# Sums of squares of queries and keys accumulate in the bank of the chunk scores

### Which function is being tuned?

```python
def attn_heads(aq, ak, av, q_g, k_g):
    B, T, _ = aq.shape
    q = rms_norm(aq.reshape(B, T, A_HEADS, A_HEAD_DIM), q_g)
    k = rms_norm(ak.reshape(B, T, A_HEADS, A_HEAD_DIM), k_g)
    v = av.reshape(B, T, A_HEADS, A_HEAD_DIM)
    return q, k, v

def mlstm_chunk(carry, inp):
    ...
    s = jnp.einsum("bthd,bshd->btsh", q, k) * w_intra
    num = jnp.einsum("btsh,bshd->bthd", s, v) + w_state[..., None] * jnp.einsum("bthk,bhkv->bthv", q, C)
    ...
```

### Which lines change?

The product of squares and the block matrix is written to `pS`, the bank of the chunk scores, claimed with `take("S", ...)` in place of the next shared bank from `fill`. ScalarE's logarithm reads `pS`. The bank S is also claimed by `m_dec` (chunk scores, freed by `SW_done`) and by the attention scores (freed by `p_exp`). Matmul shapes, counts and the order of the list stay as they are; the turns of A, B and G after each such product are other ones.

```diff
@@ -762,8 +762,8 @@
                     nm, c4 = a
                     pe.wait_ge(setup_v, "blk64")
                     pe.wait_ge(qsq_done, t, nm, c4)
-                    pb = fill((t, "qkn", nm, c4), rstd_ln, t, nm, c4)
-                    pe.i.matmul(pb[:, 0:NT], lhsT=blk64[:], rhs=qsq2[c4 % 2][:, 0:NT], start=True, stop=True).then_inc(
+                    take("S", rstd_ln, t, nm, c4)
+                    pe.i.matmul(pS[:, 0:NT], lhsT=blk64[:], rhs=qsq2[c4 % 2][:, 0:NT], start=True, stop=True).then_inc(
                         *qkn_full.up(t, nm, c4))
                 elif name == "tm":
                     nm, j = a
@@ -1101,7 +1101,7 @@
                     nm, c4 = a
                     act.wait_ge(qkn_full, t, nm, c4)
                     act.wait_free(rstd_ring.take(qkn_done, t, nm, c4)[1])
-                    act.i.activation(out=rstd[:, 0:NT], in_=BANK[acc_slot[t, "qkn", nm, c4]][:, 0:NT], func=AF.Ln, bias=EPS, scale=1.0 / 64).then_inc(
+                    act.i.activation(out=rstd[:, 0:NT], in_=pS[:, 0:NT], func=AF.Ln, bias=EPS, scale=1.0 / 64).then_inc(
                         *rstd_ln.up(t, nm, c4))
                     act.wait_ge(rstd_ln, t, nm, c4)
                     act.i.activation(out=rstd[:, 0:NT], in_=rstd[:, 0:NT], func=AF.Exp, scale=-0.5).then_inc(
```

### What does the profiler show before the change?

One profiled execution on the slowest core, in us unless ns is written; L12 is line 12 of the kernel. 1 busy time (PEld: TensorE's weight loads), 2 busy tenths in 40 slices (PEclk: granted clock), 3 DMA queues, 4 the chain that ended last, 5 costly groups with the idle time before them and its releaser, 6 DMA issues.

```text
span 1775.3 us, 26893 instructions; the slowest of 8 cores (1761.7 to 1775.3 us)
## 1 busy us (share of the span) xinstructions
PE 1410.7 (79%) x7916; PEld 637.9 (36%) x7916; DVE 997.5 (56%) x1809; ACT 818.5 (46%) x1669; POOL 326.7 (18%) x419
## 2 busy tenths in 40 slices
PE   3766878889888888879676657798889888898787
PEld 1333334334443343334233333334334433343233
DVE  3754945567466834574346325775677456834552
ACT  2482634555455524463224236534555455535440
POOL 1122213111310112102201021023111310121011
PEclk9987989989998989979678859999999998999899
DMA  8885785423461214534453343244513451244314
GB/s 213 182 197 120 144 166 172 161 72 119 143 214 48 96 61 156 178 129 167 140 180 108 120 180 122 72 141 158 177 72 119 149 207 48 96 143 150 142 48 166
DMA packets 59588, 243.07 MB, mean 137 GB/s; under 512 B 7564, under 2 KB 11444, under 8 KB 38712
## 3 DMA queue, kind: packets, MB, share of 16 engines
q1 hardware_dynamic: 55704, 223.45, 37.2%
q0 software_dynamic: 3744, 17.90, 6.6%
HBM read 227.45 MB, written 40.17 MB: 151 GB/s over the span
## 4 chain that ended last, share of the span: by engine, by line
PE 50%; DVE 18%; issue 12%; ACT 9%; DMA 8%; POOL 2%; DVEq 1%; SPq 0%; ACTq 0%; POOLq 0%
PE ps_pA L758 7%; PE ps_pB L758 5%; PE ps_pA L950 5%; DVE sb_cacc L1309 4%; PE ps_pB L950 3%; DMA sb_wbuf<-wscr 3%; PE ps_pX L895 3%; PE ps_pTG L950 3%; PE ps_pTG L977 3%; PE ps_pB L776 2%; PE ps_pA L776 2%; PE ps_pB L977 2%; PE ps_pA L977 2%; DVE sb_qkT L1316 1%; DMA sb_ybuf<-x_p 1%
## 5 line engine op out<-in xcount | busy, mean ns | idle before, releaser
L758 PE MATMUL ps_pA<-sb_hT,sb_wbuf 128*128 128x512 bf16 (+1 forms) x928 | 223.0, 387 | 12.8 <-DVE sb_scr_mz L1377 3.4
L758 PE MATMUL ps_pB<-sb_hT,sb_wbuf 128*128 128x512 bf16 (+1 forms) x856 | 193.7, 370 | 17.7 <-ACT sb_zbuf L1061 6.1
L1309 DVE SCALAR_TENSOR_TENSOR sb_cacc<-sb_zbuf,sb_cw,sb_cacc 128x512 f32<-128x512 bf16 (+1 forms) x240 | 155.6, 656 | 29.0 <-ACT sb_zbuf L1061 13.1
L1146 ACT ACTIVATE sb_PT<-ps_pSS 128x1024 bf16<-128x1024 f32 (+1 forms) x112 | 80.9, 723 | 125.3 <-PE ps_pSS L875 111.3
L1633 POOL TENSOR_TENSOR sb_mixT<-sb_stage 128x512 bf16<-128x512 f32 (+1 forms) x72 | 87.9, 1221 | 244.8 <-DVE sb_stage L1504 213.3
L1627 POOL TENSOR_TENSOR sb_haT<-sb_scr_n,sb_scr_a 128x512 bf16<-128x512 f32 (+1 forms) x34 | 51.3, 1509 | 423.6 <-DVE sb_scr_a L1480 423.6
L758 PEld LDWEIGHTS ps_pA<-sb_hT,sb_wbuf 128*128 128x128 bf16 x928 | 84.7, 104 | 123.0 <-issue 53.2
L950 PE MATMUL ps_pA<-sb_hT,sb_wbuf 128*128 128x512 bf16 (+1 forms) x480 | 112.7, 379 | 8.6 <-DMA sb_wbuf<-wscr 6.8
L758 PEld LDWEIGHTS ps_pB<-sb_hT,sb_wbuf 128*128 128x128 bf16 x856 | 74.4, 100 | 112.5 <-issue 42.5
L1480 DVE RECIPROCAL sb_scr_a<-sb_scr_a 128x256 f32<-128x256 f32 (+1 forms) x68 | 110.4, 1636 | 7.6 <-ACT sb_scr_a L1153 7.6
L895 PE MATMUL ps_pX<-sb_PT,sb_Vr 128*64 128x512 bf16 (+1 forms) x448 | 75.0, 327 | 37.7 <-DVE sb_PT L1462 19.5
(11 more groups left out here) (268 smaller groups left out, 2732.1 us busy)
## 6 DMA issues: line engine op xcount, KB each, us to landing
sb_wbuf<-wscr SPq DMA_DIRECT2D x144, 1024.0 KB, 5.7
sb_xin<-x_p SPq DMA_DIRECT2D x30, 512.0 KB, 7.7
sb_ybuf<-x_p SPq DMA_DIRECT2D x48, 256.0 KB, 7.8
y_p<-sb_ybuf SPq DMA_DIRECT2D x48, 256.0 KB, 3.1
sb_wbuf<-w_all POOLq DMA_DIRECT2D x9, 1024.0 KB, 13.0
wscr<-sb_wbuf SPq DMA_DIRECT2D x9, 1024.0 KB, 11.8
wscr<-w_all POOLq DMA_DIRECT2D x16, 512.0 KB, 11.0
sb_stage<-x_p SPq DMA_DIRECT2D x16, 256.0 KB, 3.0
```

The costliest lines, as they stand in the source:

```text
L758: i = pe.i.matmul(pb[:, 0:NT], lhsT=wv8[ws][:, kc, c4 * 128:(c4 + 1) * 128], rhs=hTv[:, kc, 0:NT], start=(kc == 0), stop=(kc == 7))
L1146: act.i.activation(out=probs(k), in_=v3(PAIR[score_pair[t, r, k]][:], 2)[:, :, 0:128 * key_tile(T, k)[3]], func=AF.Exp, scale=0.125).then_inc(
L1309: i = dve.i.scalar_tensor_tensor(out=acc[:, c], in0=z, scalar=cw[:, 4 * ch + jt:4 * ch + jt + 1], in1=acc[:, c], op0=ALU.mult, op1=ALU.add)
```

### What were the times without the change?

| what | value |
|---|---|
| time, median of 3 runs | 1774.66 us (1773.82 to 1776.87) |
| profiled execution, its own time | 1776.88 us |
| profiled execution, span of the slowest core (7) | 1775.3 us |
| spans of the other cores | 1761.7 to 1770.1 us |
| PE busy | 1410.7 us, 79% |
| VectorE (DVE) busy | 997.5 us, 56% |
| ScalarE (ACT) busy | 818.5 us, 46% |
| GpSimd (POOL) busy | 326.7 us, 18% |
| chain that ended last: PE, DVE, issue, ACT, DMA | 50%, 18%, 12%, 9%, 8% |
| granted TensorE clock, core 7 | 0.894 |

### Faster or slower?

Run time went down by 0.55%.

The changed kernel takes 1767.8 us (median of 6 runs; the kernel before beside it 1774.98 us). The ratio is 0.9945, with a 95% interval of 0.9924 to 0.9966: 9.8 us less, between 6.0 and 13.5. By the eight-core mean, which scatters less, the kernel before takes 1764.3 us (30 executions) and the changed one 1755.8 us (5 executions): 8.5 us less.

What follows compares the result with a forecast made beforehand. The prediction took TensorE as the busiest engine, held up in the change's stage by accumulator banks: 1775 us less 12 us of kept waits plus 3 us for crossings on pS, about 1766 us, range 1753 to 1778.

Steps and rivals of the forecast that it cites:

- The total: Whole kernel: about 1766 us forecast from 1775 us, with chance 0.62 of being faster by over 0.2%.
- The waits that should go: TensorE's bank waits at second gate product, projection and small product: 14.7, 6.1, 4.2 and 1.9 us, together 26.9 us, should vanish.
- A bit under half: Of the 26.9 us of bank waits, 12 us kept, since TensorE arriving earlier will wait for ScalarE and VectorE.
- 3 us given back for crossings: On pS, the new order between sums-of-squares products, chunk scores and logarithms was to cost 3 us.
- the small product behind unread chunk scores: On pS, the sums-of-squares product blocked until VectorE reads the chunk scores, 4.9 us after they are issued.
- The way to the other side: Eight long tiles each lose one or two half-4.9 us waits, ScalarE takes back the gain: 12 us later; slower chance 0.18.

### Why was the prediction right in its total, and where it missed?

**The main cause.** The product of squares no longer takes a turn of the three shared banks. With the products in the bank of the chunk scores but the turn moved on as before, the kernel took 1.001 of the time before (0.9981 to 1.004), where the whole change takes 0.9945 (0.9924 to 0.9966). By the mean span of the eight cores, over many executions, only claiming that bank costs 4.4 us, using it gives 4.1 us back, and freeing the turn brings 8.8 us. More than half of the gain is made in the one short tile of 2 x 16 tokens: the change there alone, 8 of 72 products, took 0.9966 (0.9943 to 0.999), 5.0 us by the eight-core mean, and that tile's stage went from 193.3 to 187.8 us with the whole change. The change in the eight long tiles alone, 64 products, took 0.9978 (0.9952 to 1.0003), 3.7 us by the eight-core mean.

**The total: right.** Forecast were 1766 us and 9 us gained; measured were 1767.8 us and 9.8 us by the ratio.

**The waits that should go: right.** Four rows of bank waits, 26.9 us, were to vanish, and none of them is left. The reason given, that each product would then meet a bank freed a step earlier, held only in part: the projection now meets the bank of the projection before it, and waited 16.9 us for it to be read. TensorE's idle time over the whole kernel fell by 5.9 us (365.7 to 359.8, eight-core means of one execution each), not by 26.9.

**"A bit under half", 12 us kept because the chain also runs through ScalarE and VectorE: the size came out near, the picture didn't.** No row set that share, so that the total came out near is in part luck. It was meant for the long tiles, where the 26.9 us mostly stood. There the saving is handed on within the step: in a long tile of the trace after, the projection waited 2.59 us for ScalarE's read of the projection before, in all 16.9 us at L758, where 18.8 us had stood at the second gate product:

```profile
304.72 1.89 PE L758 MATMUL ps_pA<-sb_hT,sb_wbuf 128*128 128x512 bf16 x8 [2.59 <-ACT sb_qraw L1090]
```

ScalarE in turn waits for VectorE to empty one of two buffers, 27.9 us in all. With ScalarE's logarithm and exponential cut down to copies the kernel fell to 0.9802 without the change and 0.9795 with it, and the wait for VectorE's emptying stayed (32.8 us): so it isn't ScalarE's own work on the norm that takes the saving. That VectorE's place in the order takes it is read from the trace; no run took it away. And what idle time was saved in tiles 5 to 7 (94.2 to 92.6 us), the clock took back: for the same matmuls the busy time rose from 441.0 to 442.6 us, with 92.4 us at the lower level of the clock before and 101.7 us after.

**The step that missed: that time kept means idle time of TensorE saved.** In the short tile's stage, over eight cores, PE's idle time fell from 55.3 to 53.7 us, but its busy time from 138.1 to 134.1 us, for the same matmuls. The granted clock was 0.80 before and 0.82 after, and 0.80 to 0.81 in each of the three other kernels that leave the short tile without a freed turn, 0.82 in the one that changes the short tile only. Over the whole kernel, in 9 to 30 executions each, the cores were at the lower level for 356.0 us before, 346.0 us with the short tile changed and 367.9 us with the long tiles changed: the change pays in clock in one place and costs clock in the other. On core 7, the lower of the two levels (1.2 GHz, 0.50) lasted 30.7 us on end before the change, and 3.4 and 13.6 us after it. Ahead of the fall both show the same long wait for VectorE, 3.44 and 3.42 us; behind it, the kernel before adds waits of 0.41, 1.22 and 0.41 us until the next but one gate product, the changed one a single wait of 1.21 us, and there it is back at 2.4 GHz. The Trainium skill tells of this pattern in "TensorE: Matmul & The Clock Gate", section "A second HAM failure mode: psum-queue depth-cycling": when matmul groups cycle through accumulator banks, small idle stretches between them can make the clock swing between its two levels, and throughput is lost to that. The trace agrees in kind, as the clock swings between its two levels at products that wait for banks, with 30.7 us at half clock against 17.0; its first fall, though, follows one long wait and not many small ones. That the changed waits are what brings the clock back sooner is argued from the order of events; the clock wasn't varied by itself.

**3 us given back for crossings: right, but by the other wait.** With only the claim on the chunk scores' bank added to the kernel before, it took 1.0019 (0.9997 to 1.0042), 3.4 us by the ratio and 4.4 us by the eight-core mean. The forecast feared the small product behind unread chunk scores, up to 4.9 us at a time. That wait came to 0.4 us, once. What crossed were waits for the logarithm, 8.0 us at the chunk scores and 7.7 us at the small product in the changed kernel. A part of the 8.0 us isn't new: right behind the chunk scores, the wait of the transposes for VectorE fell from 13.4 to 1.5 us, and to 1.6 us with the claim alone.

**The way to the other side, 1787 us:** it needed one or two of those waits in each long tile. The profile of the changed kernel's slowest core shows none of them. Its sum doesn't come out either: eight tiles with one or two waits of half 4.9 us are 20 to 39 us, not 12.

### What carries over to other kernels?

When several products rotate through a few banks, count how many take a turn per step: a tiny product costs as much turn as a large one, and moving it out so that the count meets the number of banks lets every product meet the bank of its own kind. Then ask of each bank wait that goes which read comes next in that place; where another engine paces the step, the wait only changes its name. A stage of short work that hangs on small waits may pay in clock and not in idle time, so compare PE's busy time for the same matmuls too.

### What did the runs show of the hardware that was not expected?

- Identical matmuls in the same order cost PE 4.0 us less busy time in one 190 us stage (138.1 to 134.1 us, mean of eight cores), with 1.6 us less idle time, at a granted clock of 0.82 in place of 0.80.
- The same change, made in different tiles, moved the time at the lower level of the clock both ways: 356.0 us before, 346.0 us with it in the short tile only, 367.9 us with it in the long tiles only (eight-core means over 30, 10 and 9 executions), while both kernels became faster.
- The same code differed by 3.4 us over the first four tiles (727.3 and 723.9 us, eight-core means) between two executions, so a stage difference of that size in one trace proves nothing without a kernel that leaves the stage alone.
- Replacing the logarithm by a copy and shrinking the exponential to one column, which also took away 24 of 42 table loads of 1.28 us, took 57 us off ScalarE's busy time (818.5 to 761.9 us, slowest cores) and 2.0% (35 us) off the kernel, though ScalarE was busy only 46% of the span.
